# A Fourier branch computed from token sums of the input, on eight Trainium2 cores

## Chip, cores, metric

The kernel runs on all 8 cores of one Trainium2 chip (two dies of four cores). Time is device microseconds of the slowest core, as a median of runs. Every core streams all the weights from HBM by itself; the cores share out the 512 tokens, 64 to a core, and exchange nothing.

## The reference, cut to what matters

One layer of a hybrid block: model width 2048, 512 latent tokens `x`, 256 context tokens `ctx`, everything float32.

```python
u = modulate(rms_norm(x, norm1_g), sh1, sc1)          # h * (1 + scale) + shift, one scale and shift per channel
xa, ya, xb, xc, gl = split(u @ w_in, [1024, 2048, 2560, 3072])
lru  = (h_f + h_b) * gelu(ya) @ w_lru_out             # 8 heads, conv of 4 taps, scans over all tokens, both ways
pool = multiscale_pool(xb) ...                        # within rows of 64 tokens
four = real(fft2(xc, over tokens and over the 128 channels of each of 4 groups)) @ w_fourier
mix  = (g_lru * lru + g_pool * pool + g_four * four) @ w_out
x = x + g1 * mix;  x = x + g2 * swiglu(modulate(rms_norm(x), sh2, sc2))
return rms_norm(x, norm_f_g)
```

The real part of the 2-D transform is a cosine and a sine sum over tokens and channels. An output token needs all 512 input tokens, but the sum over tokens commutes with `@ w_in`, and with the modulation, up to the shift times the sum of the wave over the tokens.

## The kernel before, in words

**Stream.** SyncE issues one list of weight transfers in the order of `ORDER` (L563; the small ones at L560 in the listing of the profile). A big entry is 1 MiB (`ENTRY`, 2048 floats in each of 128 partitions), a small one 256 KiB (`SMALL`). The ring `w_raw` has seven big slots; from the first small entry on, the seventh is cut in four small ones. Nine more slots (`late_raw`) come free late: six after the last small entry, two after the first entry of `out`, one after the last vector entry (`slots`). SyncE waits until the user of the slot's former content is done, then issues; it is one queue in order.

**Kinds of entry.** "n" (panel) entries hold 4 tiles of 128 rows by 512 columns. PE multiplies a small stationary tile (64 own tokens, or the two modulation vectors) by them (L611, two halves of the array side by side), 4 matmuls for an entry; a float32 matmul leaves two PE records. After a panel's last entry ScalarE moves the row block out (`evacuate`, L779), PE turns it to channels by partition (`turn`, L649) and an engine uses it. "v" entries (`ada_v`, L973) are consumed by VectorE alone. "w" (wide) entries are columns of `w_in` whose outputs are needed for all tokens: ScalarE splits off a high part (`high`, L766), VectorE the rest (`low`, L965), and PE makes three fp32r products a tile (L635 to L638) against `u_hi`, `u_lo`, for 512 tokens and, for the heads, 256 context tokens too. The string `MIX` fixes the order of the v, w and n entries of the middle of the stream; a planner (`plan`) with costs for each piece of work lays every task of ScalarE, VectorE and PE into the step of a stream entry, and each engine then runs its list in order, with semaphores.

**Stages.** (1) `ada`: 32 panel entries make shift and scale. Meanwhile the 6 MiB of `x_all` land; ScalarE squares them (L901), PE adds them over the channels with a matrix of ones (16 pairs, L716 and L717; the own tokens at L723, 16 matmuls), ScalarE takes the roots, VectorE inverts (L1198) and norms the 16 tiles (L1202), and PE spreads the row of `c` (L732). (2) `modulation1` (L1119 to L1122) makes `own_u`; then `input_high` and `input_low` modulate and split all 16 tiles (L924, L939 on ScalarE, L1129, L1140 on VectorE), a quarter at each of the first four wide entries. (3) The middle, 164 entries of `MIX`: 64 v, 48 w, 52 n. The first 16 w are the Fourier groups g = 0 to 3: the input of the group for 512 tokens, then `four_in`, `four_channels` (PE L659, ScalarE L824), `four_tokens` (PE L671), `four_out`. The other 32 w are the 8 heads: `conv` on VectorE (L1064, L1066), and for each of two directions `gates` (PE L684, ScalarE L834), `decay`, `roots`, `scan` (L1075 to L1084); `own` (L1090 to L1095) adds both directions and picks the own 64 tokens with a mask and a reduction. A head's `scan` shares its tiles with the next, so heads follow one another. (4) `TAIL`: 16 entries of `gate_lru`, 8 of `lru` (which need `own` of all 8 heads), then `out`, the feed-forward `ff_gate`/`ff_up`, `down`.

`MIX` of before begins

```
vvwnnwnnwnnwvvvnnwwvwwnvnwwvvvvwwvvvwwwvvnwvww
```

Of the kernel before, what the change touches and what calls it, by code (L numbers as in the profile page):

```python
# [20 lines left out]
F32R = mybir.dt.float32r  # L21
ALU = mybir.AluOpType
# [29 lines left out]
HI_RING = 4  # L52
# [8 lines left out]
MIX = "vvwnnwnnwnnwvvvnnwwvwwnvnwwvvvvwwvvvwwwvvnwvwwvvvnvvnnwwvvvwvwnnnwvnwvvvnnwvwvnwvnnwnvvnvvnnwwwvwvvnvnnvwvvnnwwvwvvnnnwvwvvnvnwvnvwnnnwvnwvnwvwvnnvnwnvvvnwvwnnvnwnv"  # L61
# [4 lines left out]
T_WIDE = {True: 2.8, False: 4.4}  # L66
# [29 lines left out]
MIXER = [("xb", 0, 4), ("ya", 0, 4), ("ya", 1, 4)]  # L96
# [25 lines left out]
def stream_order():  # L122
# [3 lines left out]
    wide = [("wide", g, q) for g in range(GROUPS + HEADS) for q in range(4)]  # L126
# [58 lines left out]
def panel_jobs(p):  # L185

    what, j, _ = PANELS[p]
    eng = "act" if what in ("ya", "gate_pool", "gate_four", "gate_lru") else "dve"
# [15 lines left out]
    if what == "xb":  # L204
        jobs.append((("dve", "pool_sums"), 6.0, [("dve", "use", p)]))
    return jobs


def user(p):

    return "act" if PANELS[p][0] in ("ya", "gate_pool", "gate_four", "gate_lru") else "dve"


def wide_jobs(g):

    if g < GROUPS:
        return [(("act", "four_in", g), 0.6, [("pe", "four_channels", g - 2)]),
                (("pe", "four_channels", g), 1.8, [("act", "four_in", g), ("act", "four_channels", g - 1)]),
                (("act", "four_channels", g), 1.1, [("pe", "four_channels", g), ("pe", "four_tokens", g - 1)]),
                (("pe", "four_tokens", g), 1.9, [("act", "four_channels", g), ("act", "four_out", g - 1)]),  # L220
                (("act", "four_out", g), 0.3, [("pe", "four_tokens", g)])]
    h = g - GROUPS
    jobs = [(("dve", "conv", h), 5.1, [("dve", "scan", h - 2, 1), ("pe", "four_tokens", GROUPS - 1)])]
# [10 lines left out]
def needs(entry):  # L234

    if entry[0] == "wide":
        _, g, q = entry
        if q or not g:
            return []
        return [("act", "four_in", g - 1) if g <= GROUPS else ("dve", "conv", g - 1 - GROUPS)]  # L240
# [3 lines left out]
    if what == "pool":  # L244
        before.append(("dve", "pool_sums"))
# [1063 lines left out]
```

## Time and profile before

| | |
|---|---|
| median of 3 runs | 1093.77 us (1092.87 to 1096.07) |
| profiled execution | 1098.44 us |
| its slowest core (3): span | 1096.6 us |
| spans of its cores 0 to 7 | 1085.5, 1089.3, 1089.1, 1096.6, 1078.0, 1089.7, 1084.8, 1094.1 us |
| moved in the span | 355.81 MB, mean 324 GB/s |
| busy: PE, VectorE, ScalarE | 880.8, 390.9, 286.1 us |

A span runs from the first to the last instruction of a core. The DMA share is the mean busy share of the core's 16 DMA engines. A stretch (window) row gives its bounds in us, its length, busy time and instruction count of PE, PE's weight loads (PEld), VectorE (DVE), ScalarE (ACT) and GpSimd, then the granted PE clock as a part of full speed, the DMA share and GB/s.

### The profile page before, as it was taken

What the parts mean: (1) busy time and instruction counts of PE and PEld (TensorE: products, weight loads), DVE (VectorE), ACT (ScalarE), POOL (GpSimd) and SP (SyncE); (2) the same over time, 40 slices, a digit from 0 to 9 for tenths busy, and PEclk for the clock granted to TensorE, in tenths of its full rate; (3) what the DMA queues carried; (4) which work ended last, traced back from release to release, by engine and by line L of the source; (5) the groups of instructions that cost most, each with busy time, mean ns of one, the idle gap of its engine ahead of it and who ended that gap; (6) DMA issues with size and microseconds to landing.
All of it is one profiled execution on the core that took longest, in us unless ns stands there. A gap on an engine that the chain in (4) does not pass through costs nothing.

```text
span 1096.6 us, 9878 instructions; the slowest of 8 cores (1078.0 to 1096.6 us)
## 1 busy us (share of the span) xinstructions
PE 880.8 (80%) x3896; PEld 436.0 (40%) x3896; DVE 390.9 (36%) x544; ACT 286.1 (26%) x439; POOL 0.2 (0%) x4
## 2 busy tenths in 40 slices
PE   5899659888899989898977188989998776767765
PEld 1343225665665757465623033433332222212222
DVE  1033196656678989699622301110000000000001
ACT  3220081221265375376522610110010000000000
POOL 0000000000000000000000000000000000000000
PEclk9889979988899999899998587878899999999998
DMA  9999999999899999999999979989999999999995
GB/s 281 335 319 312 340 321 321 335 308 339 289 321 331 324 336 342 322 343 325 336 344 346 337 250 334 337 280 341 344 336 337 342 345 329 341 342 328 344 343 197
DMA packets 55631, 355.81 MB, mean 324 GB/s; under 512 B 6177, under 2 KB 6433, under 8 KB 14625
## 3 DMA queue, kind: packets, MB, share of 16 engines
q1 hardware_dynamic: 54434, 353.08, 95.2%
q10 hardware_dynamic: 1152, 2.10, 0.6%
q8 instruction: 32, 0.52, 0.2%
q14 instruction: 13, 0.11, 0.0%
HBM read 354.63 MB, written 0.52 MB: 324 GB/s over the span
## 4 chain that ended last, share of the span: by engine, by line
DMA 42%; PE 40%; DVE 7%; issue 5%; ACT 4%; SPq 2%; DVEq 0%; ACTq 0%
PE bank L611 21%; DMA w_raw<-in_stream 19%; DMA late_raw<-in_stream 18%; DMA w_raw<-in_small 6%; PE bank L635 4%; PE bank L649 3%; PE bank L636 3%; PE bank L638 3%; PE bank L684 1%; DVE w_raw L973 1%; SPq L563 1%; PE bank L716 1%; PE bank L691 1%; PE bank L685 1%; DVE lb L1077 1%
## 5 line engine op out<-in xcount | busy, mean ns | idle before, releaser
L779 ACT ACTIVATE turned<-bank 128x512 f32<-128x512 f32 x65 | 38.6, 596 | 496.9 <-PE bank L611 427.3
L973 DVE SCALAR_TENSOR_TENSOR w_raw<-w_raw,c_row 128x2048 f32<-128x2048 f32 x64 | 146.1, 2288 | 57.6 <-DMA w_raw<-in_stream 57.6
L635 PE MATMUL bank<-u_hi,w_hi 128*128 128x512 f32 x320 | 121.2, 379 | 38.1 <-DVE w_lo L965 27.1
L611 PE MATMUL bank<-late_raw,v_f 128*64 128x512 f32 x376 | 97.3, 659 | 20.7 <-DMA late_raw<-in_stream 11.9
L636 PE MATMUL bank<-u_lo,w_hi 128*128 128x512 f32 x320 | 110.0, 361 | 0.0
L611 PE MATMUL bank<-w_raw,own_u 128*64 128x512 f32 x424 | 101.0, 615 | 7.6 <-DMA w_raw<-in_stream 5.8
L611 PE MATMUL bank<-w_raw,v_f 128*64 128x512 f32 x328 | 84.0, 651 | 13.7 <-DMA w_raw<-in_stream 8.4
L638 PE MATMUL bank<-u_hi,w_lo 128*128 128x512 f32 x320 | 94.0, 359 | 0.0
L635 PEld LDWEIGHTS bank<-u_hi,w_hi 128*128 128x128 f32 x320 | 63.2, 197 | 68.2 <-issue 38.2
L649 PEld LDWEIGHTS bank<-const,turned 128*128 128x128 f32 x520 | 67.4, 202 | 53.5 <-issue 53.1
L611 PE MATMUL bank<-w_raw,c_cols 128*64 128x512 f32 x256 | 66.8, 657 | 26.6 <-DMA w_raw<-in_stream 24.4
L1020 DVE TENSOR_TENSOR hid<-silu_f,bank 128x256 f32<-128x256 f32 x11 | 4.6, 421 | 231.9 <-PE bank L649 231.9
L649 PE MATMUL bank<-const,turned 128*128 128x64 f32 x520 | 75.0, 290 | 2.2 <-issue 2.2
L766 ACT ACTIVATE w_hi<-w_raw 128x512 fp32r<-128x512 f32 x48 | 30.0, 628 | 177.3 <-DMA w_raw<-in_small 160.5
L611 PE MATMUL bank<-late_raw,hid 128*64 128x512 f32 x216 | 52.3, 604 | 27.8 <-DMA late_raw<-in_stream 24.0
L636 PEld LDWEIGHTS bank<-u_lo,w_hi 128*128 128x128 f32 x320 | 63.4, 198 | 8.8 <-issue 0.5
L611 PEld LDWEIGHTS bank<-late_raw,v_f 128*64 128x64 f32 x376 | 27.2, 147 | 79.4 <-issue 52.8
L638 PEld LDWEIGHTS bank<-u_hi,w_lo 128*128 128x128 f32 x320 | 53.9, 198 | 3.2
L611 PEld LDWEIGHTS bank<-w_raw,own_u 128*64 128x64 f32 x424 | 28.3, 139 | 63.2 <-issue 54.3
L611 PEld LDWEIGHTS bank<-w_raw,v_f 128*64 128x64 f32 x328 | 23.7, 146 | 64.3 <-issue 38.7
L982 DVE SCALAR_TENSOR_TENSOR x<-bank,mod,x 128x64 f32<-128x64 f32 x16 | 3.4, 277 | 128.1 <-PE bank L649 128.1
L965 DVE TENSOR_TENSOR w_lo<-w_raw,w_hi 128x512 fp32r<-128x512 f32 x48 | 32.6, 688 | 35.4 <-ACT w_hi L766 35.4
(154 smaller groups left out, 818.1 us busy)
## 6 DMA issues: line engine op xcount, KB each, us to landing
w_raw<-in_stream SPq DMA_DIRECT2D x221, 1024.0 KB, 15.9
late_raw<-in_stream SPq DMA_DIRECT2D x95, 1024.0 KB, 32.1
w_raw<-in_small SPq DMA_DIRECT2D x52, 256.0 KB, 13.0
x_all<-in_x_all SPq DMA_DIRECT2D x4, 1536.0 KB, 23.9
gate_w<-in_gate_weights ACTq DMA_DIRECT2D x8, 256.0 KB, 9.5
x_own<-in_x_own SPq DMA_DIRECT2D x1, 512.0 KB, 20.8
out<-result SPq DMA_DIRECT2D x2, 256.0 KB, 2.1
const<-in_const SPq DMA_DIRECT2D x1, 420.0 KB, 21.3
```

The source lines that it names most:

```text
L563: sp.dma_start(raw(entry, 0, ENTRY), stream[nbig]).then_inc(landed[slot], 16)
L611: ins = pe.matmul(bank[half, p % 2, :], rows, raw(entry, i * PW, PW), start=k < 2, stop=k >= last_k - 1)
L635: pe.matmul(bank[:, b, 0:z - a], high, u_hi[:, k, a:z], start=k == 0, stop=False)
L636: pe.matmul(bank[:, b, 0:z - a], high, u_lo[:, k, a:z], start=False, stop=False)
L638: ins = pe.matmul(bank[:, b, 0:z - a], low, u_hi[:, k, a:z], start=False, stop=k == KT - 1)
L649: ins = pe.matmul(cols[:, t, :], turned[:, p % 2, t * P:t * P + P], pair, start=True, stop=True)
L684: pe.matmul(bank[:, 6 + g, :], weights, xcv(h)[:, 0:T], start=True, stop=True)
L685: ins = pe.matmul(bank[:, 3, g * TC:g * TC + TC], weights, xcv(h)[:, T:TALL], start=True, stop=True)
L766: act.activation(w_hi[:, u % HI_RING, :], raw(entry, 0, SMALL), ACT.Copy).then_inc(hi_done, 1)
L779: act.activation(turned[:, p % 2, :], bank[:, p % 2, :], ACT.Copy).then_inc(evacuated, 1)
L965: dve.tensor_tensor(lows(entry, 0, SMALL), raw(entry, 0, SMALL), w_hi[:, u % HI_RING, :].bitcast(F32), ALU.subtract).then_inc(lo_done, 1)
L973: dve.scalar_tensor_tensor(src, src, 1.0, c_row[:, :], ALU.mult, ALU.mult, accum_out=mod2[:, a - G1, t:t + 1]).then_inc(ada_v_done, 1)
```

## The change

Same bytes in the stream: 16 small w entries go, the 4 big entries of a new panel `("xb", 1)` with the same columns of `w_in` come; `MIX` has 152 entries (64 v, 32 w, 56 n), in a new order. The token sums are now taken first, on the normed and not yet modulated input: in the `ada` stage PE turns each of the 16 tiles (`turn_x`, 4 transposes), ScalarE copies it out (`x_turned_of`), PE multiplies it by the 128 columns of `tokens`, cosine and sine of the own 64 (`mix_tokens`, 4 matmuls), VectorE copies the result to `z` (`z_of`). After the modulation vectors are there, ScalarE scales `z` and VectorE adds the shift (`z_scale`, `z_shift`, 16 instructions each). The panel uses `z` as its stationary operand, 128 wide; `four` then sums over the channels. The sums of squares move from PE to VectorE (`add_squares`), and step numbers move with them; `w_hi` has 3 buffers in place of 4. One tap of the convolution moves from VectorE to ScalarE (`tap`), and `own` reads the own tokens at a register's offset. `MIX` begins

```
vnnnvnvvnvnnnwnvwvvnnnnwnvwvnnvwvnvvwnvwvvnwnvnnwwvv
```

The diff, cut to its core:

```diff
-HI_RING = 4
+HI_RING = 3
-MIXER = [("xb", 0, 4), ("ya", 0, 4), ("ya", 1, 4)]
+MIXER = [("xb", 0, 4), ("xb", 1, 4), ("ya", 0, 4), ("ya", 1, 4)]
...
-    wide = [("wide", g, q) for g in range(GROUPS + HEADS) for q in range(4)]
+    wide = [("wide", GROUPS + h, q) for h in range(HEADS) for q in range(4)]
...
-SQUARE_STEPS = {1 + k // 2: (k, k + 1) for k in range(0, KT, 2)}
-SUM_STEP, ROOT_STEP, NORM_STEP = 9, 9, 10
-SPREAD_STEP, SILU_STEP = 10, 11
+SQUARE_STEPS = {2 + q: range(PT * q, PT * q + PT) for q in range(4)}
+SUM_STEP, ROOT_STEP, NORM_STEP = 6, 6, 7
+SPREAD_STEP, SILU_STEP = 6, 6
-SQUARES = 4
-NORM_AT = [NORM_STEP + k * (2 * D // PW * KT // KC - NORM_STEP) // KT for k in range(KT)]
+SQUARES = 3
+NORM_AT = [NORM_STEP + k * (2 * D // PW * KT // KC - NORM_STEP - 1) // KT for k in range(KT)]
...
+                if (what, j) == ("xb", 1):
+                    return z[:, k, :], (z_done, 1)
...
+                    elif (what, j) == ("xb", 1):
+                        ins = pe.matmul(bank[:, p % 2, :], rows, raw(entry, i * PW, PW), start=k == 0, stop=k == last_k)
...
+                    if PANELS[p][:2] == ("xb", 1):
+                        ins = pe.transpose(bank[:, 2, t * P:t * P + P], turned[:, p % 2, t * P:t * P + P], ident[:, :])
...
+            def four():
+
+                pe.wait_ge(columns_used, PANEL_AT["xb", 1] + 1)
+                for g in range(GROUPS):
                     for v in range(2):
-                        ins = pe.matmul(bank[:, 3, 0:OWN], waves[:, t, v * P:v * P + P], tokens[:, t, v, :],
-                                        start=t == 0 and v == 0, stop=t == n - 1 and v == 1)
+                        ins = pe.matmul(bank[:, 3, g * OWN:g * OWN + OWN], wave[:, v * P:v * P + P], y_own[:, g, v * OWN:v * OWN + OWN],
+                                        start=v == 0, stop=v == 1)
...
+            def squares_sums():
+
+                pe.wait_ge(square_sums, 2)
+                pe.matmul(bank[:, 4, :], ones[:, :], square_sum[:, 0:T], start=True, stop=True)
+                pe.matmul(bank[:, 5, 0:TC], ones[:, :], square_sum[:, T:TALL], start=True, stop=True)
+                pe.matmul(bank[:, 6, 0:OWN], ones[:, :], square_sum[:, TALL:TALL + OWN], start=True, stop=True).then_inc(summed, 1)
+
+            def token_sums_of():
+
+                pe.wait_ge(const_landed, 32)
+                for t in range(T // P):
+                    ins = pe.matmul(bank[:, 3, 0:2 * OWN], ones[:, :], tokens[:, t, :, :], start=t == 0, stop=t == T // P - 1)
+                ins.then_inc(sums_ready, 1)
+
+            def turn_x(k):
+
+                pe.wait_ge(normed, k + 1)
+                if k == 0:
+                    pe.wait_ge(ident_ready, 1)
+                    pe.wait_ge(c_row_ready, 1)
+                else:
+                    pe.wait_ge(x_turned_out, k)
+                for t in range(T // P):
+                    ins = pe.transpose(bank[:, 7, t * P:t * P + P], x_all[:, k, t * P:t * P + P], ident[:, :])
+                ins.then_inc(x_turns, 1)
+
+            def mix_tokens(k):
+
+                pe.wait_ge(x_turned_out, k + 1)
+                if k < 2:
+                    pe.wait_ge(sums_out, 1)
+                else:
+                    pe.wait_ge(z_out, k - 1)
+                here = bank[:, 3 + 3 * (k % 2), 0:2 * OWN]
+                for t in range(T // P):
+                    ins = pe.matmul(here, x_turned[:, k % 2, t, :], tokens[:, t, :, :], start=t == 0, stop=t == T // P - 1)
+                ins.then_inc(z_ready, 1)
...
+                if s in NORM_AT:
+                    k = NORM_AT.index(s)
+                    turn_x(k)
+                    if k:
+                        mix_tokens(k - 1)
+                if s == NORM_AT[-1] + 1:
+                    mix_tokens(KT - 1)
...
+                elif what == "z_scale":
+                    act.wait_ge(scale1_done, 1)
+                    act.wait_ge(z_out, KT)
+                    for k in range(KT):
+                        act.activation(z[:, k, :], z[:, k, :], ACT.Copy, scale=scale1[:, k, 0:1]).then_inc(z_scaled, 1)
...
+            def tap(h):
+
+                act.wait_ge(wide_used, WIDE_BEFORE["wide", GROUPS + h, 3] + 1)
...
             def own(h):

                 dve.wait_ge(scanned, 2 * h + 2)
-                states = lb[:, 0, 0:T]
-                link(dve.tensor_tensor(states, states, lb[:, 1, 0:T], ALU.add))
-                blocks = states.rearrange("p (b n) -> p b n", n=OWN)
-                link(dve.tensor_tensor(blocks, blocks, spread(mask, OWN), ALU.mult))
-                link(dve.tensor_reduce(lt[:, 0:OWN], states.rearrange("p (b n) -> p n b", n=OWN), AX.X, ALU.add))
+                mine = bass.ds(first_token, OWN)
+                link(dve.tensor_tensor(own_sum[:, :], lb[:, 0, mine], lb[:, 1, mine], ALU.add))
...
+            def add_squares(ks):
+
+                for k in ks:
+                    dve.wait_ge(squared, k + 1)
+                    src = squares[:, k % SQUARES, :]
+                    if k == 0:
+                        dve.tensor_copy(square_sum[:, 0:TALL], src).then_inc(squares_added, 1)
+                    else:
+                        dve.wait_ge(squares_added, k)
+                        ins = dve.tensor_tensor(square_sum[:, 0:TALL], square_sum[:, 0:TALL], src, ALU.add)
+                        ins.then_inc(square_sums if k == KT - 1 else squares_added, 1)
...
+                elif what == "z_shift":
+                    for k in range(KT):
+                        dve.wait_ge(z_scaled, k + 1)
+                        ins = dve.scalar_tensor_tensor(z[:, k, :], token_sums[:, :], shift1[:, k, 0:1], z[:, k, :], ALU.mult, ALU.add)
```

## Rows read from the trace of the kernel before

**Rows 1.** The page of core 3: its head, and the chain that ended last.

```profile
span 1096.6 us, 9878 instructions; the slowest of 8 cores (1078.0 to 1096.6 us)
...
DMA 42%; PE 40%; DVE 7%; issue 5%; ACT 4%; SPq 2%; DVEq 0%; ACTq 0%
```

**Rows 2.** Windows of core 3: stretches of 20 us, from 20 to 1080, with a DMA share under 0.95.

```profile
80.00:100.00 20.00, 20.00 (x94) 7.48 (x92) 7.08 (x10) 1.75 (x3) 0.00 (x0) 0.93 0.88 269
...
140.00:160.00 20.00, 8.50 (x31) 4.80 (x32) 19.96 (x32) 17.83 (x28) 0.00 (x0) 0.66 0.94 319
160.00:180.00 20.00, 17.92 (x79) 8.89 (x79) 13.48 (x15) 5.45 (x10) 0.00 (x0) 1.00 0.93 313
...
220.00:240.00 20.00, 16.31 (x68) 12.53 (x68) 12.40 (x13) 5.36 (x9) 0.00 (x0) 0.83 0.89 300
...
280.00:300.00 20.00, 17.14 (x74) 11.86 (x76) 13.07 (x17) 4.95 (x8) 0.00 (x0) 0.83 0.76 274
...
360.00:380.00 20.00, 19.63 (x102) 15.42 (x99) 18.18 (x23) 8.64 (x11) 0.00 (x0) 0.94 0.92 323
...
620.00:640.00 20.00, 6.88 (x28) 2.89 (x30) 7.38 (x9) 7.98 (x15) 0.00 (x0) 0.61 0.70 236
...
720.00:740.00 20.00, 20.00 (x81) 7.34 (x78) 0.00 (x0) 2.86 (x4) 0.00 (x0) 0.80 0.82 261
```

**Rows 3.** The DMA queue's waits: waiter, releaser: total us, times, longest.

```profile
SPq L563 <- PE bank L611: 602.7, 210, 30.9
SPq L560 <- PE bank L638: 88.1, 18, 13.9
```

**Rows 4.** Timeline of PE, ada stage: start, length, line, instruction, [idle before].

```profile
44.85 1.94 PE L611 MATMUL bank<-w_raw,c_cols 128*64 128x512 f32 x8 [1.56 <-DMA w_raw<-in_stream]
...
47.66 1.08 PE L716 MATMUL bank<-squares,ones 128*128 128x512 f32 x2
...
49.01 1.02 PE L716 MATMUL bank<-squares,ones 128*128 128x512 f32 x2
...
67.13 3.74 PE L723 MATMUL bank<-sq_own,ones 128*128 128x64 f32 x32
...
85.98 7.09 PE L611 MATMUL bank<-w_raw,c_cols 128*64 128x512 f32 x32
93.00 1.10 PE L649 MATMUL bank<-const,turned 128*128 128x64 f32 x8
```

**Rows 5.** Timeline of VectorE in the same stage.

```profile
72.20 5.35 DVE L1198 RECIPROCAL rstd<-rstd 128x832 f32<-128x832 f32 x1 [4.70 <-ACT rstd L912]
```

**Rows 6.** Chain of waits, a piece of the middle: start, length, what.

```profile
188.29 1.73 PE bank L659 x8
```

**Rows 7.** Timeline of PE, the first wide entry.

```profile
151.50 0.77 PE L635 MATMUL bank<-u_hi,w_hi 128*128 128x512 f32 x1 [13.62 <-DVE w_lo L965]
...
152.92 0.63 PE L635 MATMUL bank<-u_hi,w_hi 128*128 128x512 f32 x1
153.35 0.63 PE L636 MATMUL bank<-u_lo,w_hi 128*128 128x512 f32 x1
...
154.97 0.39 PE L635 MATMUL bank<-u_hi,w_hi 128*128 128x512 f32 x1
155.20 0.39 PE L636 MATMUL bank<-u_lo,w_hi 128*128 128x512 f32 x1
```

**Rows 8.** Groups by line and form: count, busy us, mean ns, idle before.

```profile
L1202 DVE TENSOR_TENSOR x_all<-x_all,rstd 128x768 f32<-128x768 f32 x16 | 14.4, 951 | 0.0
...
L1093 DVE TENSOR_REDUCE lt<-lb 128x64 f32<-128x512 f32 x8 | 8.4, 1052 | 0.3
...
L1064 DVE TENSOR_SCALAR xcv_even<-bank,prm 128x512 f32<-128x512 f32 x4 | 3.2, 808 | 2.2 <-PE bank L671 2.2
```

**Rows 9.** Timeline of ScalarE at the end of the middle.

```profile
568.46 0.60 ACT L779 ACTIVATE turned<-bank 128x512 f32<-128x512 f32 x1 [20.76 <-PE bank L649]
```

**Rows 10.** Timeline of PE at the end of the heads.

```profile
632.38 5.24 PE L611 MATMUL bank<-w_raw,lru_own 128*64 128x512 f32 x16 [26.30 <-DVE lru_own L1095]
```

More of the change, by code:

```diff
@@ L245, in needs @@
         before.append(("dve", "pool_sums"))
+    if (what, j) == ("xb", 1):
+        before.append(("dve", "z_shift"))
     if what == "four":
-        before.append(("act", "four_out", GROUPS - 1))
+        before.append(("act", "four_out"))
     if what == "lru":
@@ L294, in plan @@
                     clock["pe"] = max(clock["pe"], done.get(name, 0))
-            if entry[:2] == ("wide", 0):
+            if entry[:2] == ("wide", GROUPS):
                 if eng == "act":
@@ L315, in plan @@
             elif kind == "panel" and eng == "pe":
-                clock["pe"] = max(clock["pe"], landed) + T_PANEL * width(entry) / ENTRY
+                clock["pe"] = max(clock["pe"], landed) + (T_WHOLE if (what, j) == ("xb", 1) else T_PANEL * width(entry) / ENTRY)
             if kind != "ada_v" and eng == "pe":
@@ L348, in plan @@
                 clock["dve"] = input_ready + 2.5
+                pending["act", "z_scale"] = (5.0, [])
+                pending["dve", "z_shift"] = (3.6, [("act", "z_scale")])
                 add(use, "modulation1", on=("dve",))
@@ L696, in task @@
                     turn(*arg)
-                elif what == "four_channels":
-                    four_channels(*arg)
-                elif what == "four_tokens":
-                    four_tokens(*arg)
+                elif what == "four":
+                    four()
                 elif what == "gates":
@@ L945, in _ @@
                     own_squares()
[L946 removed]
+                    token_sums_out()
                     root1_of()
[L948 removed]
                     c_row_of()
[L950 removed]
+                if s in NORM_AT:
+                    x_turned_of(NORM_AT.index(s))
+                if entry and entry[:2] == ("wide", GROUPS):
                     input_high(entry[2])
@@ L1052, in conv @@
             def conv(h):
-                dve.wait_ge(wide_used, WIDE_BEFORE["wide", GROUPS + h, 3] + 1)
-                dve.wait_ge(four_ready, GROUPS)
-                for k in (CONV_LEFT, *(k for k in range(CONV_W) if k != CONV_LEFT)):
-                    tap = prm_of("conv_w", HEADS * k + h, 1)
+                dve.wait_ge(tapped, h + 1)
+                shifted = [k for k in range(CONV_W) if k != CONV_LEFT]
+                for k in shifted:
+                    weight = prm_of("conv_w", HEADS * k + h, 1)
                     shift = k - CONV_LEFT
@@ L1202, in _ @@
                     dve.tensor_tensor(x_all[:, k, :], x_all[:, k, :], rstd[:, 0:TALL], ALU.mult).then_inc(normed, 1)
-                if entry and entry[:2] == ("wide", 0):
+                    if k:
+                        z_of(k - 1)
+                if s == NORM_AT[-1] + 1:
+                    z_of(KT - 1)
+                if entry and entry[:2] == ("wide", GROUPS):
                     input_low(entry[2])
```

194 lines of the change are left out of this document (97 added, 97 removed).

## The prediction

> **What bounds the kernel now.** I read the page of the slowest core first. Its span is 1096.6 us for 355.81 MB, and the chain that ended last is shared by DMA, 42%, and PE, 40% [rows 1]: a stream kernel whose PE is close behind. The question is then not how busy PE is, but when the DMA engines stand idle, for only that can be won while the bytes stay the same. So the second view is the windows of 20 us. Between 20 and 1080 us eight of them have a DMA share under 0.95 [rows 2]. Their idle time is (1 - share) x 20: 2.4 us at 80, 1.2 at 140, 1.4 at 160, 2.2 at 220, 4.8 at 280, 1.6 at 360, 6.0 at 620 and 3.6 at 720 us, together 23.2 us. That is the ledger on which the change can draw. The fastest core of the same execution, with the same instructions and bytes, has a span of 1078.0 us, which fits: a core that stops less ends sooner.
>
> Who stops the queue is in its own waits: for PE at the panel matmuls, 602.7 us, most of it harmless because transfers are still in flight, and 88.1 us for a small slot that wide entries have not yet freed, up to 13.9 us at once [rows 3]. Stage by stage: at 80 to 100 us PE is busy all the time (20.00 of 20), behind with the ada entries because of the sums of squares. At 140 to 180 us PE stood still for 13.62 us until the first wide entry had its input [rows 7]. At 220 to 380 us it is the small slots. At 620 to 640 us all slots are full while PE waits 26.30 us for the last head [rows 10], and PE starts the tail with that backlog, works at 20.00 of 20 for long and still holds the ring at 720 us [rows 2].
>
> The sum is made against the profiled execution, 1098.44 us, of which 1096.6 is the span; the median of the runs is 4.7 us lower. I take the gain in span off the median.
>
> **The ada stage.** 16 entries of 256 KiB go, 4 of 1 MiB come, 4 MiB either way; SyncE has 12 fewer issues and fewer small-slot waits to stand in, and nothing is moved past it on another queue. A MiB takes 3.09 us (319 GB/s at share 0.94 is 339 at full share [rows 2]).
>
> PE loses 16 pairs of sums of squares, 1.35 us each (49.01 less 47.66), 21.6 us, and the own sums, 3.7 us [rows 4]; three matmuls and the token sums put back about 2.5 us. It gains, for each of 16 tiles, 4 transposes and 4 matmuls with 128 moving columns, 16 records if a transpose leaves two like the rest. No row has this size. From below: 32 records of 64 columns took 3.74 us, 0.117 each, which is the pace of the weight loads [rows 4]. From above: 8 records of 256 columns took 1.73 us, 0.216 each [rows 6], so 3.5 us a tile. At 128 columns the moving part is half of 0.216, 0.108, and lies under the 0.117 of the loads; I take 0.12, 1.9 us a tile, 30 us in all, near the lower end for that reason. Net, PE has some 8 us more in the stage.
>
> When does it start? The last quarter of x is issued just ahead of the entry that PE got at 44.85 [rows 4], so it lands near 42. One square, four adds of 0.95 [rows 8], a reduction of twice the 1.05 [rows 8], 1.6 on PE, some 2.5 for roots with their table load, the reciprocal of 5.35 [rows 5], `own_u` and the first norm: about 61 us. Before, the reciprocal alone ended at 77.6 us. VectorE's 15 adds, 14 us, lie in time in which it waited. From step 7 to 29 PE has 7.09/4 + 1.10/4 = 2.05 us for an entry with its share of a turn [rows 4] and 16 x 1.9 / 23 = 1.32 for tiles, 3.4 in all. Entry 29 is then done at 61 + 23 x 3.4 = 139 us, and it lands at 44.85 + 25 x 3.09 = 122: 17 us late. The queue runs dry when an entry is used later than its sixth successor lands, 18.5 us. So no idle, but with 1.5 us in hand: this is the tight place. I book 2.4 us at 80 won, and 1.5 us of new idle here.
>
> **Modulation.** `own_u` comes about 8 us later than before, as PE is that much later, at 150 us; but now 8 of the first 13 entries of the middle are panels that need only it or `z`, so PE's 13.62 us of standstill go, and `input_high` and `input_low` run under them. `z_scale` and `z_shift`, 32 instructions of 128 columns, I bound by 0.2 and 0.4 us each, between 3 and 6 us on either engine; they precede the panel that lands near 160 us and hide behind the stream. Of 2.6 us at 140 to 180 I keep 1.0.
>
> **The middle.** Removed on PE: 16 wide entries of 12 products spaced 0.23 us (155.20 less 154.97 [rows 7]), 44 us; four times `four_channels`, 1.73 us [rows 6], and `four_tokens`, as long: 14 us. Added: 4 entries full width, 4 matmuls each of about 0.9 us (from the 512 columns in the 1.35 pair), 14 us, and 3 us of turn and `four`. Net -41 us on PE. VectorE sheds 16 `low`, the tap, at least 0.81 of the 512 columns alone for each head [rows 8], and the two passes and the reduction of `own` (1.05 us [rows 8]): 8 x 1.86 = 15 us by these rows alone; ScalarE breaks even. The tap's price if unhidden is 8 x 1.3 us on the heads' chain, less than what `conv` and `own` give back. Three `w_hi` buffers in place of four cost nothing while ScalarE need not run four entries ahead; without that cover, one `high` a wide entry comes onto PE's path. Heads start 17 MiB earlier in the stream (their last small entry of head 0 is at entry 57 of the list against 87) and are spread wider. The three windows at 220, 280 and 360, 8.6 us, come from small slots and PE behind; with 16 of 48 small entries gone I keep 4.0.
>
> **The tail.** Head 7's last small entry comes 3 MiB, 9 us, earlier, `own` is 2.4 us shorter a head, and the stream ahead has lost less. The queue can run 14 entries past the first `lru` entry, 43 us. PE needs to be 6 us sooner for the stop at 620 to go; I keep 0.5 of 6.0. With no backlog the one at 720 us goes too: 0.5 of 3.6.
>
> **Sum.** Left: 0 + 1.0 + 4.0 + 0.5 + 0.5 + 1.5 new = 7.5 us of 23.2. Gain 15.7 us: 1093.8 - 15.7 = 1078 us.
>
> **Rivals.**
> A, tiles dear (slower): 3.5 us a tile, the upper row, in the ada stage. 16 x 1.6 = 25 us more on PE, and with 1.5 us in hand nearly all of it reaches the queue: 1078 + 24 = 1102. It decides from 2.9 us a tile on, where the whole gain is gone. For it: each tile passes PE, ScalarE, PE, VectorE. Against: transposes of tile k and products of tile k-1 alternate, with an entry between. Chance 0.07.
> B, the clock falls. In the trace PE worked at half pace (0.43 us between products at 152.92 and 153.35 against 0.23 later) just after 13.62 us of standing still [rows 7], the 1.2 GHz level; the window's mean grant was 0.66 [rows 2]. Transposes that did not hold the clock would have that pace while PE is occupied. 64 of them at double cost are 15 us more, and if the entries between them slow down too, 1.8 us each for 23 entries, 41 more: 1093 to 1130, say 1110. Against: the engine has panel matmuls in every step. Chance 0.05.
> The Trainium skill ("TensorE: Matmul & The Clock Gate", Part 4: PE-mode transpose) speaks for B: it holds that a transpose does not count as activity that brings the full clock. By that rule the sum would be B's; no row here shows a transpose.
> C, order and not load (smaller gain). ScalarE stood 20.76 us in an `evacuate` while the last heads' work lay behind it in its list [rows 9]. If such waits, and not the amount of work, set the stalls in the middle and the tail, less work does not move them: of the 13.2 us that I drop there 11 stay, 1078 + 11 = 1089. Chance 0.17.
> D, shared HBM. If all eight cores stop less, each may get less: at 280 us, with 0.76 busy, the core had 274/0.76 = 360 GB/s for its busy share; but at 620, with 0.70, 236/0.70 = 337 [rows 2]. Half the gain: 1086. Chance 0.08.
> E, PE without a pause gets a lower clock: 0.80 granted at 720 to 740 us, PE 20.00 of 20 busy [rows 2]; 0.93 at 80. At 0.80 the 23 steps of 3.4 us take 20 us more, less 2 in hand and 2 for the slower landings: 1094. Chance 0.10.
>
> **The numbers.** My own case has 0.53. The measurement tells 0.3%, 3.3 us, from nothing. Faster: own case, C and D, 0.78. Within 0.3%: E, 0.10. Slower: A and B, 0.12. Range: down to the whole ledger gone, 1070.6, less 2.5 for the spread of the runs: 1068; up to 1092, above C and D and with the milder half of E. What is left out is A, B and the rest of E, some 2 in 10.
>
> **What would show it.** DMA share at 80 to 100 us near 1.00; eight or sixteen PE records a tile at about 0.12 us from 61 us on; PE busy without a gap to 148 us, then at panels from 151; no stop at 620, PE's wait for the last head under 15 us; granted clock over 0.9 at 720 us. Wrong if the windows from 100 to 160 show shares under 0.9 (A, B, E), if the stop at 620 is there at nearly 6 us (C), or if shares are 1.00 and GB/s lower than 335 (D).

## The result, and the profile after

The changed kernel takes 1080.81 us (median of six runs, 1078.82 to 1092.52) against 1095.27 us (1092.87 to 1106.02) for the kernel before beside it: a ratio of 0.987 with a 95% interval of 0.9826 to 0.9914. Repeated later, it gave 0.980 (0.9772 to 0.983) and 0.9796 (0.9726 to 0.9866). The forecast was 1078 us, 15.7 us less than before; by the medians 14.5 us less was measured here, and 22.8 and 25.0 us in the repeats. Executions in which one die runs over 1% longer than the other at a lower clock, or which lie over 1.5% above the fastest of their kernel, are in the medians but not in the ratios; by the ratios both repeats gain about 22 us.

The windows come first, as they did before. The profiled execution took 1092.52 us, near the top of the six, and the last three columns (granted clock, DMA share, GB/s) say why. Windows of the changed kernel, core 3, the slowest:

```profile
80.00:100.00 20.00, 20.00 (x100) 10.72 (x102) 4.50 (x9) 3.47 (x6) 0.00 (x0) 0.81 0.98 279
100.00:120.00 20.00, 20.00 (x99) 10.17 (x96) 3.90 (x9) 2.28 (x4) 0.00 (x0) 0.81 0.99 288
120.00:140.00 20.00, 20.00 (x100) 10.73 (x102) 4.70 (x9) 2.98 (x5) 0.00 (x0) 0.81 0.97 288
140.00:160.00 20.00, 17.26 (x86) 9.03 (x82) 5.87 (x11) 3.81 (x10) 0.00 (x0) 0.79 0.99 283
160.00:180.00 20.00, 15.33 (x41) 5.37 (x42) 16.23 (x31) 7.82 (x19) 0.00 (x0) 0.71 0.98 292
...
280.00:300.00 20.00, 16.60 (x64) 13.39 (x63) 19.86 (x23) 3.48 (x7) 0.00 (x0) 0.69 1.00 333
...
620.00:640.00 20.00, 16.06 (x87) 7.62 (x83) 2.54 (x6) 2.61 (x7) 0.00 (x0) 1.00 1.00 313
720.00:740.00 20.00, 14.54 (x70) 5.11 (x66) 0.42 (x1) 0.98 (x2) 0.00 (x0) 1.00 0.99 330
```

The same for core 0 of the same execution:

```profile
80.00:100.00 20.00, 20.00 (x122) 11.00 (x122) 5.66 (x12) 3.60 (x7) 0.00 (x0) 1.00 1.00 326
100.00:120.00 20.00, 20.00 (x116) 9.98 (x112) 5.06 (x10) 3.47 (x6) 0.00 (x0) 1.00 0.98 334
120.00:140.00 20.00, 20.00 (x124) 11.34 (x122) 5.29 (x11) 2.88 (x5) 0.00 (x0) 1.00 1.01 349
```

All stops of [rows 2] are gone: the shares of 0.76 at 280, 0.70 at 620 and 0.82 at 720 us are 0.99 or 1.00. But core 3 moved only 279 to 288 GB/s from 80 to 160 us, with PE busy without a gap until 140 us at a granted clock of 0.81 (between the half level, 1.2 GHz, and the full one, 2.4 GHz), while core 0 had 1.00, the full level, and 326 to 349 GB/s until 140 us. Four windows at 285 and one at 292 in place of some 340 GB/s are 80 x 55/340 + 20 x 48/340 = 16 us, and the spans differ by 15.7. The spans and mean clocks of the cores:

```profile
core 0: 1075.0 us, clock 0.861
...
core 2: 1090.6 us, clock 0.879
core 3: 1090.7 us, clock 0.884
core 4: 1076.0 us, clock 0.921
```

Mind that the mean clock of a span is no guide: core 0, with the lower mean, is 15.7 us faster. The clock costs time where PE has no slack, which here is the `ada` stage. A full DMA share is no proof of a full stream either; the GB/s beside it shows the loss. Short memory bandwidth would look alike in these columns. Against it, from 80 to 160 us a transfer of 1 MiB took 7.3 us from issue to landing on core 3 (median of 23) and 9.4 us on core 0 (of 27), and SyncE stood waiting for PE in 72.5 of the 80 us on core 3 and in 68.0 on core 0. So the transfers of core 3 did not take longer; fewer of them were issued, because PE gave the slots back later.

The PE timeline of core 0 shows the spread of the c row (L752) and the new tile work (start, length; L731 transposes, L743 products with the token waves, L625 ada entries):

```profile
56.33 6.76 PE L752 MATMUL bank<-c_row,ones 1*128 1x512 f32 x8 [1.57 <-ACT rstd L955]
...
66.63 0.81 PE L731 MATMUL bank<-ident,x_all 128*128 128x128 f32 x4
...
75.49 0.66 PE L731 MATMUL bank<-ident,x_all 128*128 128x128 f32 x4
75.98 1.06 PE L743 MATMUL bank<-const,x_turned 128*128 128x128 f32 x8
76.97 1.94 PE L625 MATMUL bank<-w_raw,c_cols 128*64 128x512 f32 x8
```

A tile is 76.97 - 75.49 = 1.48 us: four transposes leave one record each, four products two each, 12 records and not 16. The first tile comes at 66.6 us. The same view of core 3 shows what PE does just ahead of it, the spread of the c row and an ada entry, and a later tile at the clock of 0.81, 77.62 - 75.87 = 1.75 us long; under it VectorE's timeline with the reciprocal, whose counterpart in [rows 5] began at 72.20 (the first norm ends 2.3 us after the reciprocal, at 63.8 us on both cores):

```profile
56.27 5.26 PE L752 MATMUL bank<-c_row,ones 1*128 1x512 f32 x8 [1.57 <-ACT rstd L955]
61.45 3.68 PE L625 MATMUL bank<-w_raw,c_cols 128*64 128x512 f32 x8
65.06 1.12 PE L731 MATMUL bank<-ident,x_all 128*128 128x128 f32 x4
...
73.60 2.33 PE L625 MATMUL bank<-w_raw,c_cols 128*64 128x512 f32 x8
75.87 0.75 PE L731 MATMUL bank<-ident,x_all 128*128 128x128 f32 x4
76.44 1.25 PE L743 MATMUL bank<-const,x_turned 128*128 128x128 f32 x8
77.62 2.33 PE L625 MATMUL bank<-w_raw,c_cols 128*64 128x512 f32 x8
```

```profile
56.16 5.35 DVE L1276 RECIPROCAL rstd<-rstd 128x832 f32<-128x832 f32 x1 [3.83 <-ACT rstd L955]
```

From these rows one can say how near the stage is to its edge. A step of it costs PE an entry, a quarter of a turn and 16/23 of a tile. On core 0 that is 1.87 + 0.26 + 1.03 = 3.2 us a MiB, which is the pace of the stream (3.09); at the clock of core 3 it is 2.27 + 0.31 + 1.22 = 3.8 us, or 276 GB/s, close to the 279 to 288 that core 3 moved. Both are estimates.

At the other end, the wait for the last head fell from the 26.30 us of [rows 10], and the small-slot waits (the last two lines, 22.6 us together, are what remains of the 88.1 us in [rows 3]). PE timeline, then the DMA queue's waits, core 3:

```profile
606.10 5.00 PE L625 MATMUL bank<-late_raw,lru_own 128*64 128x512 f32 x16 [11.94 <-DVE lru_own L1134]
```

```profile
SPq L573 <- PE bank L625: 584.9, 211, 12.6
...
SPq L568 <- PE bank L647: 14.1, 2, 9.4
...
SPq L570 <- PE bank L647: 8.5, 3, 6.2
```

### The profile page after: what moved, and what is told of

Its sections match the earlier page's. It is cut to its first block, busy times and chain, and to the rows that moved or that the text cites. A ratio compares the mean times of both kernels' runs of the same rounds, so it can differ in the third digit from the quotient of the medians.

```text
span 1090.7 us, 9681 instructions; the slowest of 8 cores (1070.9 to 1090.7 us)
## 1 busy us (share of the span) xinstructions
PE 872.6 (80%) x3770; PEld 421.2 (39%) x3770; DVE 377.6 (35%) x559; ACT 296.3 (27%) x464; POOL 0.2 (0%) x4
## 4 chain that ended last, share of the span: by engine, by line
DMA 49%; PE 37%; DVE 7%; issue 3%; ACT 2%; SPq 1%; DVEq 0%; ACTq 0%
DMA late_raw<-in_stream 29%; DMA w_raw<-in_stream 19%; PE bank L625 18%; PE bank L644 3%; PE bank L661 3%; PE bank L645 3%; PE bank L647 3%; DVE w_raw L1019 2%; PE bank L743 2%; DMA w_raw<-in_small 1%; PE bank L682 1%; PE bank L622 1%; PE bank L731 1%; PE bank L683 1%; PE bank L689 1%
## 5 line engine op out<-in xcount | busy, mean ns | idle before, releaser
L625 PE MATMUL bank<-late_raw,v_f 128*64 128x512 f32 x392 | 95.9, 611 | 46.9 <-DMA late_raw<-in_stream 33.0
L625 PE MATMUL bank<-w_raw,own_u 128*64 128x512 f32 x424 | 118.4, 699 | 9.9 <-DMA w_raw<-in_stream 3.2
L644 PE MATMUL bank<-u_hi,w_hi 128*128 128x512 f32 (+1 forms) x256 | 101.7, 397 | 18.8 <-DVE w_lo L1011 8.2
L625 PE MATMUL bank<-w_raw,c_cols 128*64 128x512 f32 x256 | 80.6, 771 | 31.2 <-DMA w_raw<-in_stream 31.2
L625 PE MATMUL bank<-w_raw,v_f 128*64 128x512 f32 x312 | 76.6, 613 | 28.8 <-DMA w_raw<-in_stream 16.4
L645 PE MATMUL bank<-u_lo,w_hi 128*128 128x512 f32 (+1 forms) x256 | 92.4, 379 | 0.0
L644 PEld LDWEIGHTS bank<-u_hi,w_hi 128*128 128x128 f32 x256 | 58.0, 227 | 48.3 <-issue 11.5
L647 PE MATMUL bank<-u_hi,w_lo 128*128 128x512 f32 (+1 forms) x256 | 74.8, 379 | 0.0
L625 PEld LDWEIGHTS bank<-late_raw,v_f 128*64 128x64 f32 x392 | 25.4, 138 | 112.3 <-DMA late_raw<-in_stream 59.6
L625 PE MATMUL bank<-late_raw,hid 128*64 128x512 f32 x200 | 48.4, 604 | 24.5 <-DMA late_raw<-in_stream 20.9
L625 PEld LDWEIGHTS bank<-w_raw,own_u 128*64 128x64 f32 x424 | 31.2, 154 | 73.5 <-issue 63.2
L791 ACT ACTIVATE w_hi<-w_raw 128x512 fp32r<-128x512 f32 x32 | 20.1, 629 | 118.7 <-DMA w_raw<-in_small 118.5
L625 PE MATMUL bank<-w_raw,hid 128*64 128x512 f32 x152 | 36.8, 605 | 19.4 <-DMA w_raw<-in_stream 17.5
L625 PEld LDWEIGHTS bank<-w_raw,v_f 128*64 128x64 f32 x312 | 20.5, 138 | 72.1 <-issue 32.6
L625 PEld LDWEIGHTS bank<-w_raw,c_cols 128*64 128x64 f32 x256 | 19.6, 165 | 72.1 <-issue 41.2
## 6 DMA issues: line engine op xcount, KB each, us to landing
w_raw<-in_stream SPq DMA_DIRECT2D x225, 1024.0 KB, 15.7
const<-in_const SPq DMA_DIRECT2D x1, 420.0 KB, 20.4
```

The source lines that it names most:

```text
L625: ins = pe.matmul(bank[half, p % 2, :], rows, raw(entry, i * PW, PW), start=k < 2, stop=k >= last_k - 1)
L644: pe.matmul(bank[:, b, 0:z - a], high, u_hi[:, k, a:z], start=k == 0, stop=False)
L645: pe.matmul(bank[:, b, 0:z - a], high, u_lo[:, k, a:z], start=False, stop=False)
L647: ins = pe.matmul(bank[:, b, 0:z - a], low, u_hi[:, k, a:z], start=False, stop=k == KT - 1)
L791: act.activation(w_hi[:, u % HI_RING, :], raw(entry, 0, SMALL), ACT.Copy).then_inc(hi_done, 1)
```

## The experiments

Two theories stood against each other for each part. For the modulation: **theory 1**, it has only a few us in hand on PE, so that the load and the clock there set the time, against a change whose gain lies elsewhere. For the middle and the tail: **load** (less PE and VectorE work removes the stops) against **order** (where the entries stand in the stream removes them). Runs of one group stood on one chip and share the kernel before. Of longer edits only a part is printed.

**Group one (before: 1097.88 us, 17 runs).**

`e1_after_again`: no edit.

> The changed kernel itself, once more, on the chip on which the next three run. Both theories: 0.980 to 0.990 of the kernel before. Theory 1 (the ada stage has no slack: PE's 1.5 us a tile fit only at the full clock) expects that a core whose granted clock is about 0.81 between 60 and 180 us moves some 285 GB/s there and has a span of about 1090 us, and that a core at 1.00 there moves 325 to 345 GB/s and has 1070 to 1079. Theory 2 (the stage has slack, the long cores lose their time in the middle, where their clock is low too) expects the 220 to 540 us stretch of a long core to be below 330 GB/s.

1075.06 us (1073.23 to 1075.89), ratio 0.9801 (0.9772 to 0.983). All cores had 0.92 to 0.96 of the clock from 80 to 160 us and 335 to 344 GB/s. Here the modulation had its clock, and the gain is 22.8 us. From 220 to 540 us each core moved 334 to 337 GB/s, though four of them had a mean clock of 0.81 to 0.85 there: theory 2, which puts the loss in that stretch, finds none. No core had the low clock in the modulation, so what it costs there still rests on the first measurement.

`e4_double_tiles`: each transpose and each product twice (the sums come out doubled).

```
-                for t in range(T // P):
+                for t in (*range(T // P), *range(T // P)):
```

> Every transpose and every matmul of the token sums is made twice, which adds 16 x 1.5 = 24 us to PE in the ada stage at the full clock, and changes nothing else. Theory 1: the stage has at most a few us in hand, so 17 to 24 us come onto every core: 1095 to 1105, slower than the kernel before, with 260 to 290 GB/s between 80 and 160 us on all cores. Theory 2: under 8 us more. It also tells what the DMA share reads when the ring is held by PE: under 0.9 if the share shows such time, near 1.00 if it does not.

1094.76 us, ratio 0.9982 (0.9958 to 1.0005): 19.7 us more than e1. The added work is 16 x 1.48 = 23.7 us on PE, so all but some 4 us of it reached the stream (the two intervals allow 0 to 8). Windows of core 0 (clock 1.00) and then of core 3 (0.81), whose spans were 1095.0 and 1117.7 us in the profiled execution, the longest of the eleven:

```profile
100.00:120.00 20.00, 20.00 (x132) 12.62 (x134) 4.28 (x10) 2.28 (x4) 0.00 (x0) 1.00 0.89 281
120.00:140.00 20.00, 20.00 (x139) 13.25 (x135) 4.13 (x8) 2.98 (x5) 0.00 (x0) 1.00 0.78 265
```

```profile
100.00:120.00 20.00, 20.00 (x107) 11.54 (x106) 3.54 (x7) 1.69 (x3) 0.00 (x0) 0.81 0.65 213
```

All six cores with a clock of 1.00 moved 263 to 266 GB/s from 80 to 160 us, so the load alone sets the stream's rate there: theory 1 holds for the load. Cores 2 and 3, at 0.81, moved 218 and 223.

`e3_quarter_tiles`: one block of tokens in place of four, so three quarters of the token sums are left out.

```
-                for t in range(T // P):
+                for t in range(1):
```

> Leaves out three quarters of the token sums: of each tile one transpose and one matmul in place of four each, and ScalarE copies a quarter. PE sheds about 16 x 1.1 = 18 us in the ada stage (22 at the low clock). Theory 1: the cores at the low clock no longer fall back at 80 to 180 us (330 to 345 GB/s) and no span is over 1081; a core at the full clock gains 0 to 3 us; median 1075 to 1079. Theory 2: low-clock cores still end near 1090.

1071.9 us (1071.36 to 1075.43), 0.9784 (0.9744 to 0.9824), 3.2 us below e1 and a little less than expected. PE now had some 20 us of 80 free, and it bought at most 3 us: once the stream is full there is little more to win by PE. The two runs together put 16 tiles at 1.5 us just at the edge. No core had 0.81 here either, so this run does not test what a lighter stage does for a core at that clock.

`e2_early_row`: the c row is spread at step 0, the token sums at step 4, the tiles from step 8.

```
-SUM_STEP, ROOT_STEP, NORM_STEP = 6, 6, 7
+SUM_STEP, ROOT_STEP, NORM_STEP = 6, 6, 8
+                if s == 0:
+                    spread_c_row()
```

> PE's spread of the row of c goes from the path between roots and first tile to the very start, where PE waits for its first entry; the token sums go to step 4, the tiles begin a step later (step 8). The same work in another order. Theory 1: PE is 5 to 8 us ahead at each later tile, so cores at the low clock lose 5 to 8 us less in the stage (spans 1083 to 1086 in place of 1090) and the others 0 to 2 us; median 1 to 6 us below the changed kernel. Theory 2: no change, within 0.2%.

1073.19 us (1071.43 to 1089.57), 0.9778 (0.9745 to 0.9811). 1.9 us below e1, in the forecast direction, with overlapping intervals: a gain of this size is not shown. The trace shows more. Without the c row in its way PE now stood 5.40 us before the first tile, waiting for VectorE's first norm, and that tile came at 61.0 to 64.8 us (62.9 to 66.5 in e1).

**Group two (before: 1099.0 us, 16 runs).**

`e8_warm_start`: e2 with the squares summed on PE again, to keep it busy from 20 to 60 us.

```
-                    squares_sums()
+                if s in SQUARE_STEPS:
+                    squares_sums(SQUARE_STEPS[s])
```

> The early row of c (as in e2) with the sums of squares back on PE, four tiles each at steps 2 to 5, as they arrive: 21 us more work on PE before 50 us, where it waited and had granted clocks of 0.62 to 0.87, and 14 us less on VectorE. If PE's low clock at 40 to 65 us is what made the first tile late (66 us in place of the 61 forecast), PE reaches the first tile at 60 to 62 us, and the time is 1 to 3 us under e2 (0.975 to 0.978 of before). If the clock is no matter there: as e2, within 1 us. If PE falls behind with the squares: 2 to 5 us over e2.

1074.63 us (1071.48 to 1077.24), 0.9798 (0.9758 to 0.9838). The granted clock from 20 to 60 us rose to 0.93 to 1.00, from 0.66 to 0.96 in e2 and 0.62 to 0.80 in the profile of the changed kernel. The time did not move, and the first tile came no sooner, at 63.9 to 65.4 us and not at 60 to 62: PE again stood 5.4 us waiting for VectorE's first norm. So PE's clock is not what sets that tile once the c row is early, and a low clock of PE in the first 60 us cost nothing that this run can show.

`e5_masked_own`: the changed kernel with the masked form of `own` put back.

```
-                link(dve.tensor_tensor(own_sum[:, :], lb[:, 0, mine], lb[:, 1, mine], ALU.add))
+                link(dve.tensor_tensor(states, states, lb[:, 1, 0:T], ALU.add))
+                link(dve.tensor_tensor(blocks, blocks, spread(mask, OWN), ALU.mult))
+                link(dve.tensor_reduce(own_sum[:, :], states.rearrange("p (b n) -> p n b", n=OWN), AX.X, ALU.add))
```

> The changed kernel with the old way of picking the own tokens (two passes over 512 columns and a reduction, in place of one add at a register's offset): 2.2 us longer in the chain of each head, 18 us more on VectorE. Theory L (the gain comes from less work ahead of the heads and on PE, and the changed kernel now has room in its heads): within 2 us of the changed kernel, 0.978 to 0.988 of the kernel before; no stop of the queue at 600 to 640 us. Theory H (the shorter chain of the heads is what removed the stops): 6 to 12 us slower than the changed kernel, and the stop near 620 us is back with 3 us or more.

1077.32 us (1075.7 to 1080.82), 0.9837 (0.9785 to 0.989). Small stops are back in the middle (on the mean of the cores 2.1 us from 220 to 300, 3.3 us from 400 to 540), none at 620. That speaks against theory H. The short `own` is worth 2 to 4 us, more than theory L says, but the intervals hardly part it from nothing.

`e6_before_own`: the reverse, the kernel before with the short `own`.

> The kernel before with the new way of picking the own tokens alone. Theory L: the stop at 620 us shrinks by the two last heads' 2 x 2.2 us, from 6 to 2 us or so, the stops at 220 to 380 us stay: 2 to 5 us faster than before, 0.995 to 0.998. Theory H: 8 us or more faster, 0.992 or less, and the stops at 280 and 360 us shrink too.

1096.07 us (four runs, 1089.63 to 1126.36; no interval), 0.3% below before. Windows of core 3:

```profile
280.00:300.00 20.00, 20.00 (x98) 13.12 (x98) 12.99 (x13) 10.87 (x14) 0.00 (x0) 1.00 0.79 297
...
620.00:640.00 20.00, 17.76 (x84) 7.16 (x80) 0.00 (x0) 4.26 (x15) 0.00 (x0) 0.92 0.83 290
```

Both stops stay on all eight cores, with less VectorE work and, on core 3, with a clock of 1.00 at 280. In the mean of the cores the one at 280 is 5.2 us (3.4 before), the one from 620 to 640 is 4.1 (5.9 before). That is the picture of theory L, though smaller than it says at 620.

`e7_before_light_groups`: the kernel before with two of the three products left out of the group wide entries, but for the last tile, so that the groups' sums lack their low parts.

```
-                        pe.matmul(bank[:, b, 0:z - a], high, u_lo[:, k, a:z], start=False, stop=False)
+                        if g >= GROUPS:
+                            pe.matmul(bank[:, b, 0:z - a], high, u_lo[:, k, a:z], start=False, stop=False)
```

> The kernel before, in which the 16 wide entries of the Fourier groups make one of the three products of each tile but the last (the fp32r remainders are left out of the Fourier branch's input): PE sheds 15 x 2 x 4 x 0.23 = 28 us between 150 and 300 us, all transfers, splits, orders and waits stay. Theory L: the stops at 140 to 300 us (8.6 us on core 3, less on others) shrink to 2 us or less, the stop at 620 us stays at 5 to 6 us: 3 to 8 us faster, 0.993 to 0.997. If the stops come from the order in which small entries and their slots follow each other and not from PE's load (theory C of the prediction): no change, and the stop at 280 us stays over 3 us on average.

1098.76 us (ten runs), 1.0014 (0.9974 to 1.0053). Windows of core 3 at 220, where [rows 2] had a share of 0.89, and at 280:

```profile
220.00:240.00 20.00, 20.00 (x82) 15.88 (x83) 12.49 (x13) 4.00 (x8) 0.00 (x0) 0.68 1.00 321
...
280.00:300.00 20.00, 19.28 (x72) 13.24 (x74) 11.96 (x14) 5.27 (x8) 0.00 (x0) 0.71 0.56 202
```

Taking some two thirds of the groups' wide work from PE, 29 of the forecast's 44 us, gave no time. But it was not without effect. The stops from 140 to 280 us, 2.4 us in the mean of the cores before and 5.4 on core 3, are gone: those do come from PE's load. The stop at 280 stayed, 5.2 us in the mean for 3.4. The granted clock also fell, from 0.91 to 0.95 down to 0.70 to 0.82 between 150 and 280 us, so that PE's busy time there shrank by 11 to 18 us and not by 29. And cores 0 to 3 had 8 to 10 us of new idle from 400 to 540 us, as cores 0 and 1 of e6 did; what brings it is open. So less PE work alone removes the first stops of the middle and not the one at 280, and it does not pay.

**Group three (before: 1098.39 us, 6 runs).** `e11_after_third` is the changed kernel again, as a yardstick.

> The changed kernel unaltered, as the yardstick of the two orders beside it on the same chip. 1073 to 1082 us, 15 to 24 us below the kernel before; nearer to 22 below where no core has a low granted clock in the modulation, nearer to 15 where a pair of cores has 0.81 there.

1073.39 us (1072.95 to 1078.41), 0.9796 (0.9726 to 0.9866); the idle time of its DMA engines from 20 to 860 us is 0.6 us on core 3 and at most 6.0 on any core.

`e9_old_order`: the changed kernel, its MIX replaced by the old string less its first 16 w, with four n more.

```
-MIX = "vnnnvnvvnvnnnwnvwvnnnnwnvwvnnvwvn...
+MIX = "vvnnnnnnnnnnvvvnnvnvnvvvvvvvvvnvw...
```

> The changed kernel with the order of before: MIX is the string of before without its first 16 w (the group entries that are gone) and with four n more for the new panel. Theory O, the written order took away the stops behind the modulation (spacing and earlier heads): with the old order stops of 3 to 5 us each are back near 280 and 620 us, and the time is 5 to 10 us above the changed kernel on the same chip. Theory S, it is enough that 16 of 48 small entries and their work are gone: the DMA idle time from 20 to 860 us stays under 5 us, and the time is within 2 us of the changed kernel.

1119.43 us (1114.98 to 1122.14), 1.0187 (1.0081 to 1.0294): 46 us above e11, and slower than the kernel before. Windows of core 3:

```profile
360.00:380.00 20.00, 19.83 (x94) 16.67 (x95) 16.50 (x21) 6.29 (x7) 0.00 (x0) 0.84 0.65 250
620.00:640.00 20.00, 3.77 (x7) 1.69 (x5) 4.76 (x5) 12.37 (x15) 0.00 (x0) 0.59 0.62 219
640.00:660.00 20.00, 11.19 (x48) 4.70 (x48) 5.21 (x7) 6.04 (x14) 0.00 (x0) 0.71 0.36 132
```

"It is enough that 16 small entries are gone" has fallen: with this order the change loses. The order theory had the sign, but its 5 to 10 us were far too little. In the mean of the cores 3.5 us of idle are back at 280, as it said, but also 14 between 300 and 540 and 19.5 from 620 to 660. The old string had been written for another mix of work, and its four new n stand at one place of several possible. (The beginning of the new string printed under "The change" has a v and a w too many; it is right in the edit above.)

`e10_before_new_order`: the kernel before with the changed kernel's string, less four n, and the 16 group entries put in after every third entry.

```
-MIX = "vvwnnwnnwnnwvvvnnwwvwwnvnwwvvvvww...
+MIX = "vnwnnvwnvvwvwnwvwvwnnnwnwnwvwvwnn...
```

> The kernel before with the order of the changed one: MIX is the changed kernel's string without the four n of the new panel, and with the 16 group entries put in one after every third entry from the second on. The work is that of before. Theory O, the order sets the stops: those near 280 and 620 us go or fall under 1.5 us each, and the time is 5 to 12 us below the kernel before. Theory S, the number of small entries and their work set them: at least 7 us of idle DMA time stay behind 200 us, and the time is within 3 us of before.

1200.98 us (1197.96 to 1202.9), 1.0939 (1.0834 to 1.1043). Both expectations missed: 103 us slower, with a DMA share of 0.73 to 0.87 from 200 to 800 us. The new order is thus not better in itself, at least with the group entries put in at these places; other places were not tried. Order and work fit each other, and neither half of the change, in the form tried, brings the middle's gain alone.

**By itself (before: 1092.28 us, 11 runs).** `e12_last_head_late`: only the last head's last three small entries moved to the end of the string.

```
-...vwvvvvnnnvnwwwnnvnv"
+...vwvvvvnnnvnnnvnvwww"
```

> The changed kernel with the last three small entries of the last head moved five big entries later, to the end of the mixed order (before they stood two big entries ahead of its end, in the changed kernel five); all else as it was. Theory P, the stop at 620 us is set by the place of the last head in the order: the last own is some 15 us later, PE's wait for it is 24 to 28 us where it was 12, a stop of 4 to 9 us is back between 620 and 660 us, and the time is 4 to 9 us above the changed kernel (about 1078 to 1084 us where that has 1074). Theory Q, it is set by the load of the engines (masks gone from VectorE, group work gone from PE): the last own is late by less than 8 us, no stop over 1.5 us comes back, and the time is within 2 us of the changed kernel.

1076.38 us (1070.74 to 1083.56), 0.9847 (0.9798 to 0.9897). The lateness is as theory P had it, or more: on core 0 the last `own` ends at 604.6 us (e11: 590.2), and PE waits 24.1 us for it (e11: 11.9). The stop is there on cores 2 and 3 alone, 4.6 and 4.2 us between 620 and 660; each of the six others lost 0.6 us or less. Core 0 and then core 3:

```profile
620.00:640.00 20.00, 16.06 (x86) 7.41 (x82) 2.54 (x6) 2.61 (x7) 0.00 (x0) 1.00 0.99 347
```

```profile
620.00:640.00 20.00, 17.76 (x72) 7.24 (x70) 0.00 (x0) 4.24 (x15) 0.00 (x0) 0.76 0.78 251
```

One number orders them roughly, the end of the last `own` less the DMA idle time since 20 us on that core, that is, how far the stream could have come by then:

| kernel, core | last own, us | idle before 620, us | difference | stop 620 to 660, us |
|---|---|---|---|---|
| e11, 3 | 589.6 | 0.6 | 589 | 0.0 |
| e12, 0 | 604.6 | 1.0 | 604 | 0.2 |
| e6, 3 | 617.2 | 12.4 | 605 | 3.6 |
| e12, 4 | 612.8 | 1.4 | 611 | 0.2 |
| e12, 3 | 617.6 | 5.0 | 613 | 4.2 |
| before, 3 | 632.0 | 15.6 | 616 | 6.6 |
| e9, 3 | 647.5 | 26.4 | 621 | 20.4 |

Over all cores of the kernel before, the changed one, e5, e6, e7, e9, e11 and e12, no core up to 603 us has a stop over 0.4 us, and every one above 611.5 has 3.6 us or more. Between the two it depends on the kernel: the cores of e12 have 0.6 us or less, those of e6 have 1.6 to 6.0. Core by core, five entries of place moved the number by 16 to 24 us, 21 in the mean. The changed kernel and the one before differ in three, so by this estimate 12 of the 27 us between them are the place of the last head; the rest is load, clock and the order ahead of it, which these runs don't part. The interval of the time (0.9847 beside 0.9796) does not tell e12 from the changed kernel.

## Why the prediction was right, and where not

- **The ledger** was the right account. Idle time from 20 to 1080 us was 23.2 us on core 3; where the modulation has its clock nearly all of it is won, about 22 us in e1 and e11. The sum kept 7.5 us; e11 kept 0.6 on core 3 and at most 6.0 on any core. That the first measurement came so near the sum, 14.5 us for 15.7, is luck: the sum was some 6 us too small where the clock was there, and four of the six runs, at 1078.8 to 1081.1 us, were slower than the repeats without the long cores of the other two. No profile of those four is there to show why; it stays open.
- **The tile** was 1.5 us and not 1.9: the transposes leave one record and not two. **The start** was 65.1 to 67.6 us in the profiled run and 62.9 to 66.5 in e1, and not 61. Two things delayed it. VectorE had its first norm only at 63.8 us, as its reciprocal began at 56.2; e2 and e8, in which PE waits for that norm, show that this part does not come from PE. And the c row (6.8 us on core 0, 5.3 on core 3, 3.7 on core 0 of e1) stands between sums and tiles, and I had it nowhere in the list. The two errors, -7 us over 16 tiles and +6 at the start of core 0, nearly cancelled. `own_u` was used at 147.09 us on core 0, and at 143.2 in e1, where the start was earlier; 150 was said.
- **The tight place** was in the right place. 1.5 us in hand was forecast, about 4 measured (e4), with the uncertainty said there.
- **The clock** was the expensive miss in this measurement. Rival E, 1094 us at 0.80 granted, is what core 3 of the profiled run did: 0.81, 1092.52 us; two of the six runs ended near 1092. The sign given for it, shares under 0.9 from 100 to 160 us, did not come: the shares were 0.97 to 0.99, and it was the GB/s that fell. Its cause as I put it, PE without a pause, has not held either: in e1 and e11, and on core 0, PE is as busy (20.00 of 20) at 1.00. The pair of cores 2 and 3 had the 0.81 at the same time; what chooses it stays open. My chance of 0.10 was for the whole kernel, while it fell on some cores in some executions.
- **Rival B** did not happen. With 64 transposes among the matmuls the granted clock on core 0 was 1.00 from 80 to 140 us. The Trainium skill ("TensorE: Matmul & The Clock Gate", Part 4: PE-mode transpose) holds that a transpose does not count as activity that brings the full clock. Here the transposes stood among matmuls, which may have held the clock by themselves, so the trace neither bears that rule out nor refutes it; no run has transposes alone. What fell is the sum made by it: four transposes took 0.49 us, and no run of the change reached 1110 us.
- **Rival A** is excluded by its own threshold: 1.5 us a tile against 2.9.
- **The middle is the step that failed.** I kept 4.0 of 8.6 us because "16 of 48 small entries" and 41 us of PE work are gone. 0 to 2.0 us were kept in e11 from 220 to 400 us, and the reason given does not carry it: e7 took most of the groups' products off PE, which removed the stops up to 280 us, but the largest, at 280, stayed; e9 took the 16 entries off, kept the old order and lost 46 us. The sum had no term for the order of the entries, and with e9 and e10 the middle's gain is shown to need it. Rival C was right that load alone does not remove the stop at 280, and wrong that the change would leave it, because the order was changed too. That 11 of the 13.2 us would stay did not come about. (By the two strings the heads start 18 MiB earlier and not 17; no term used it.)
- **The tail**: no stop at 620 (0.5 kept, 0.0 to 0.4 measured), none at 720, the wait 11.9 us (under 15 was said). The place of the last head, 9 us earlier in my list, is by the estimate under e12 somewhat less than half of the reason.
- **The small prices** held: `z_scale` 4.8 us and `z_shift` 4.3, within 3 to 6, and behind the stream. The panel of full width took 18.5 us of PE on core 3 and 16.9 on core 0 of e1, not 14.
- **Rival D**: with all stops gone, cores ran at 335 to 344 GB/s from 80 to 160 us in e1. No loss is seen. Core 3 of the profiled run has the sign set for D, a full share under 335 GB/s, but its transfers landed sooner than those of core 0 and not later.

## What to carry to other kernels

In a kernel whose DMA queue is always just full, list the idle stretches of the DMA engines and ask for each what holds the slot; a written order of entries is part of that answer as much as the work, so here both had to change together; when you judge an edit with a new order, try the edit under the old order and the order without the edit. Find the stage in which PE has least in hand and count there in clock as well as in instructions: 4 us in hand is less than a 0.81 clock takes in 60 us. Here the squares on PE at the start (e8) and a low clock of PE in the middle (e1) cost nothing that the runs can show.

## What the runs showed of the hardware that was not expected

- The granted clock of 0.81 is a real pace and stays window after window: an ada entry took 2.27 us on core 3 (75.87 less 73.60) and 1.87 on core 0. It came to pairs of neighbouring cores (2 and 3 in the profiled run, in e4 and, later in the span, in e12), while cores 0 and 1 had 1.00 in the same stretch. What chooses the pair is open.
- DMA share and rate part ways: 0.98 at 284 GB/s on core 3 of the changed kernel from 80 to 160 us, 0.65 at 213 GB/s on core 3 of e4 at 100 us, both with PE as the limit. Why the first is not lower was not tried.
- A transpose of 128 x 128 in fp32 leaves one record, spaced 0.12 us (0.49 us for four); a product of the same size leaves two, 0.25 us a product.
- Less work on PE can come with a lower clock: in e7 PE shed products of some 29 us at the full clock from 150 us on; between 150 and 280 us the granted clock went from 0.91 to 0.95 down to 0.70 to 0.82, and PE's busy time fell by 11 to 18 us only.
- Low clock in the middle of e1 (core 3, 0.76 and 0.79 at 220 and 280 us, PE 20.00 of 20) went with 337 and 340 GB/s: there it is free.

```profile
220.00:240.00 20.00, 20.00 (x84) 14.74 (x83) 13.39 (x14) 10.05 (x14) 0.00 (x0) 0.76 1.00 337
...
280.00:300.00 20.00, 20.00 (x91) 14.98 (x91) 17.50 (x20) 10.65 (x16) 0.00 (x0) 0.79 1.00 340
```
